# Order of the half-width expert matmuls: two experts in turn by matmul, or in turn by 1 MB unit

### What is the reference?

```python
def _hier_moe(x, ...):
    ...                                   # router: 2 of 16 experts for each token
    combine = jnp.sum(jax.nn.one_hot(expert_id, N_EXPERTS, dtype=jnp.float32) * weights[..., None], axis=1)
    h = jax.nn.silu(jnp.einsum('td,edf->etf', xt, w_gate)) * jnp.einsum('td,edf->etf', xt, w_up)
    h = h * combine.T[:, :, None].astype(h.dtype)
    return jnp.einsum('etf,efd->td', h, w_down).reshape(B, S, D)
# x: 256 x 2048, w_gate and w_up: 16 x 2048 x 512, w_down: 16 x 512 x 2048, all float32
```

### Which lines change?

In `gate_up`, and in the down product of all pairs but the last, the matmuls of one unit now follow each other: four of expert 0, then four of expert 1. The wait for a unit's landing stands ahead of its own four matmuls, and its release (`m_used`) at its own last one. The last quarter of the down product (`f = 3`) keeps the alternation by matmul, and so does the whole down product of the last pair (the branch `"last"`). The products, their operands and their number are the same.

```diff
@@ -510,17 +510,14 @@
                     pe.wait_ge(xg_out, 1 + q + m * 4)
                     for w in range(2):
                         for a in range(2):
-                            _, landed_, value = unit(4 * q + 2 * w + a)
+                            src, landed_, value = unit(4 * q + 2 * w + a)
+                            half = slice(a * SLOTS, (a + 1) * SLOTS)
                             pe.wait_ge(landed_, value)
-                        for kk in range(4):
-                            k = 4 * q + kk
-                            for a in range(2):
-                                src = unit(4 * q + 2 * w + a)[0]
-                                half = slice(a * SLOTS, (a + 1) * SLOTS)
+                            for kk in range(4):
+                                k = 4 * q + kk
                                 ins = pe.matmul(main[0][half, w, :], xg[:, k, half], src[:, kk * DE:(kk + 1) * DE],
                                                 start=(k == 0), stop=(k == KT - 1))
-                                if kk == 3:
-                                    ins.then_inc(m_used, 1)
+                            ins.then_inc(m_used, 1)
 
                 def put(c):
                     if fixed != 0:
@@ -576,24 +573,32 @@
                             last_scatter(d - 1, m)
                     last_scatter(len(pieces) - 1, m)
                     return
-                for f in range(DE // P):
+                def down(f, a, c):
+                    half = slice(a * SLOTS, (a + 1) * SLOTS)
+                    return pe.matmul(att[half, c, :], hT[:, f, half], unit(4 * QUADS + 2 * f + a)[0][:, c * 512:(c + 1) * 512],
+                                     start=(f == 0), stop=(f == DE // P - 1))
+
+                for f in range(DE // P - 1):
                     if f % 2 == 0:
                         pe.wait_ge(ht_out, 1 + f // 2 + m * 2)
                     for a in range(2):
                         _, landed_, value = unit(4 * QUADS + 2 * f + a)
                         pe.wait_ge(landed_, value)
-                    for c in range(4):
-                        if f == 0 and c == 2:
-                            pe.wait_ge(sc_free, 1 + m * 8)
-                        for a in range(2):
-                            src = unit(4 * QUADS + 2 * f + a)[0]
-                            half = slice(a * SLOTS, (a + 1) * SLOTS)
-                            ins = pe.matmul(att[half, c, :], hT[:, f, half], src[:, c * 512:(c + 1) * 512],
-                                            start=(f == 0), stop=(f == DE // P - 1))
-                            if c == 3:
-                                ins.then_inc(m_used, 1)
-                            elif f == DE // P - 1 and a == 1:
-                                ins.then_inc(y_ps, 1)
+                        for c in range(4):
+                            if f == 0 and a == 0 and c == 2:
+                                pe.wait_ge(sc_free, 1 + m * 8)
+                            ins = down(f, a, c)
+                        ins.then_inc(m_used, 1)
+                for a in range(2):
+                    _, landed_, value = unit(4 * QUADS + 2 * (DE // P - 1) + a)
+                    pe.wait_ge(landed_, value)
+                for c in range(4):
+                    for a in range(2):
+                        ins = down(DE // P - 1, a, c)
+                        if c == 3:
+                            ins.then_inc(m_used, 1)
+                        elif a == 1:
+                            ins.then_inc(y_ps, 1)
 
             for m in range(FIRST):
                 step(m)
```

### What did one profiled run look like?

How to read it: one execution, slowest core, us unless ns; L and a number is a source line. 1 busy time by engine, 2 the same in 40 slices (tenths; PEclk the granted TensorE clock), 3 DMA queues, 4 the chain that set the end, 5 groups by cost and what they waited for, 6 DMA issues and landing times.

```text
span 1342.5 us, 17750 instructions
## 1 busy us (share of the span) xinstructions
PE 1311.3 (98%) x7285; PEld 965.2 (72%) x7285; DVE 584.2 (44%) x757; ACT 483.3 (36%) x671; POOL 28.2 (2%) x49
## 2 busy tenths in 40 slices
PE   9999999999999999999999999999999999999894
PEld 8999989998888888888888888744354443544442
DVE  4387444546545645454555554615122021220207
ACT  4454344436465544454333433412121121211211
POOL 1000000400000000000100000000000000000000
PEclk9999999999999999999999999999999999999998
DMA  9767555545444445554556795799999999999995
GB/s 302 257 197 262 174 188 189 188 158 181 164 148 165 156 141 185 190 172 157 187 187 231 271 381 185 277 380 357 423 421 421 421 421 422 421 421 421 421 407 225
DMA packets 120462, 364.95 MB, mean 272 GB/s; under 512 B 11529, under 2 KB 17097, under 8 KB 96337
## 3 DMA queue, kind: packets, MB, share of 16 engines
q1 hardware_dynamic: 114080, 359.58, 72.1%
q10 hardware_dynamic: 6320, 4.49, 1.1%
HBM read 361.95 MB, written 2.10 MB: 271 GB/s over the span
## 4 chain that ended last, share of the span: by engine, by line
PE 89%; DMA 8%; DVE 2%; SPq 1%; ACT 0%; issue 0%; DVEq 0%
PE main L1119 19%; PE main L1121 19%; PE main L1120 19%; PE main L520 13%; PE att L591 6%; DMA mraw<-in_expert_w_down_dram 5%; PE att L474 4%; DMA mraw<-in_expert_w_up_dram 2%; PE att L1368 1%; DMA raw<-in_w_in_dram 1%; PE main L486 1%; PE main L487 1%; PE att L1351 1%; PE att L1387 1%; PE att L1383 1%; PE att L1338 0%
## 5 line engine op out<-in xcount | busy, mean ns | idle before, releaser
L1785 DVE TENSOR_TENSOR wlo<-raw,whi 128x2048 fp32r<-128x2048 f32 x134 | 308.1, 2299 | 353.9 <-ACT whi L1534 353.9
L1534 ACT ACTIVATE whi<-raw 128x2048 fp32r<-128x2048 f32 x134 | 256.1, 1912 | 413.5 <-PE main L1121 410.6
L520 PE MATMUL main<-mraw,xg 128*64 128x512 f32 x1024 | 225.5, 595 | 1.1 <-DMA mraw<-in_expert_w_up_dram 1.0
L1119 PE MATMUL main<-whi,xhi 128*128 128x512 f32 (+1 forms) x544 | 203.8, 375 | 0.0
L1121 PE MATMUL main<-whi,xlo 128*128 128x512 f32 (+1 forms) x544 | 201.7, 371 | 0.0
L1120 PE MATMUL main<-wlo,xhi 128*128 128x512 f32 (+1 forms) x544 | 201.5, 370 | 0.0
L520 PEld LDWEIGHTS main<-mraw,xg 128*64 128x64 f32 x1024 | 72.1, 137 | 137.1 <-issue 135.9
L1119 PE MATMUL main<-xhi,whi 128*128 128x256 f32 (+1 forms) x560 | 159.5, 285 | 1.0 <-DVE wlo L1917 0.5
L1120 PE MATMUL main<-xlo,whi 128*128 128x256 f32 (+1 forms) x560 | 158.4, 283 | 0.0
L1121 PE MATMUL main<-xhi,wlo 128*128 128x256 f32 (+1 forms) x560 | 158.4, 283 | 0.0
L1121 PEld LDWEIGHTS main<-whi,xlo 128*128 128x128 f32 x544 | 102.5, 188 | 17.6
(11 more groups left out here) (331 smaller groups left out, 1340.3 us busy)
## 6 DMA issues: line engine op xcount, KB each, us to landing
raw<-in_w_in_dram SPq DMA_DIRECT2D x95, 1024.0 KB, 5.0
mraw<-in_expert_w_gate_dram SPq DMA_DIRECT2D x64, 1024.0 KB, 19.1
mraw<-in_expert_w_up_dram SPq DMA_DIRECT2D x64, 1024.0 KB, 20.6
mraw<-in_expert_w_down_dram SPq DMA_DIRECT2D x64, 1024.0 KB, 17.3
raw<-in_w_branch_dram SPq DMA_DIRECT2D x24, 1024.0 KB, 5.1
raw<-in_w_out_dram SPq DMA_DIRECT2D x16, 1024.0 KB, 6.5
xin<-in_x_dram SPq DMA_DIRECT2D x4, 512.0 KB, 8.3
out_dram<-out_acc SPq DMA_DIRECT2D x8, 256.0 KB, 2.0
```

The source lines that it names most:

```text
L520: ins = pe.matmul(main[0][half, w, :], xg[:, k, half], src[:, kk * DE:(kk + 1) * DE], start=(k == 0), stop=(k == KT - 1))
L1119: pe.matmul(o, ah, bh, start=start, stop=False, skip_group_check=skip)
L1534: act.activation(whi[:, u % SPLIT, 0:n], raw[:, slot, 0:n], ACT.Copy).then_inc(hi_done, 1)
L1785: dve.tensor_tensor(wlo[:, u % SPLIT, 0:n], raw[:, slot, 0:n], whi[:, u % SPLIT, 0:n].bitcast(F32), ALU.subtract).then_inc(lo_done, 1)
```

### How fast was the old version?

| what | before |
|---|---|
| median of 3 runs | 1341.87 us (1341.77 to 1343.75) |
| the profiled execution's own time | 1344.68 us |
| its span in the trace | 1342.5 us |
| PE busy | 1311.3 us (98%), 7285 matmul instructions |
| PE waits of the gate, up and down products for landings | 1.0 us (L520) and 5.8 us (L591) |
| bytes moved | 364.95 MB, mean 272 GB/s |
| granted TensorE clock, mean | 0.995 |

### What happened to the run time?

New time over old: 1.0372, so slower.

The changed kernel takes 1392.57 us (median of 4 runs, 1391.8 to 1393.45) against 1342.38 us in the same session, a ratio of 1.0372 with a 95% interval of 1.036 to 1.0384: 50 us slower.

The account below looks back on a forecast made before the run. The prediction took PE to become the sole limit: 1341.9 us before, plus 235 us of lost overlap, less 8 us of waits for landings, gives 1569 us, with a range of 1535 to 1635 us.

Parts of the forecast that it names:

- lost overlap of the two halves: Experts' stage: eight instructions in a row go into one column half, so less runs side by side; 235 us on PE.
- each half-width instruction takes about 436 ns and that alternation hides half of it: Gate, up and down products: each instruction streams about 436 ns; alternating the two experts leaves 218 ns each.
- The weight load of 137 ns: Half-width matmuls of the experts: each instruction's weight load, 137 ns, is hidden too.
- only the last of a run can overlap the first of the next: Where runs meet: one instruction overlaps, so four runs take (32 - 3) x 0.436 = 12.64 us instead of 6.98.
- The term for a block of 32: Gate and up product: four runs of eight take 5.66 us more; four such blocks make 22.6 us a pair.
- that of the two last gate and up blocks: Last two of a pair's four gate and up blocks: each counted separately at 5.66 us more.
- that of the down product: Down product, all pairs but the last: six of eight runs change, 18.3 us instead of 10.5, or 7.8 more.
- The sum: Whole kernel, time added on PE: 8 x 22.6 + 7 x 7.8 = 235 us.
- the waits for landings would go: PE's waits for loads, 1.1 + 6.4 us, vanish as PE becomes the sole limit; 8 us taken off.
- the finer waits and releases would bring nothing: Experts' stage: the earlier releases buy nothing, since transfers are then ahead of PE.
- The way to the other side: Half-width f32 matmul costs 218 ns in any order; about 1339 us; chances 0.02 faster, 0.06 within 0.2%.
- none (1631): Where runs meet: no overlap at all, 8 x 27.9 + 7 x 10.5 = 297 us more, so 1631 us.

### Why was the prediction wrong in size?

The prediction said 1569 us, between 1535 and 1635; the changed kernel took 1392.57, against 1342.38 before. The direction and the mechanism, lost overlap of the two halves, were right; one step of it, how much still overlaps, was wrong, and with it the size.

The cause of the slowdown is the order of the matmuls. The kernel with the new order but joint waits and joint releases took 1392.25 us, as the changed one did with 1392.57. The two experts of a pair use the two column halves of the array (64 stationary columns each), the halves run side by side only while both have instructions, and with eight in a row on one half, one half stands empty for four of them at the start of each block, and the other for four at its end. A block of 32 then takes 4 + 24 / 2 + 4 = 20 steps of 429 ns where alternation takes 16.

- That each half-width instruction takes about 436 ns and that alternation hides half of it was right. The changed kernel's trace shows 429 ns between the starts of two instructions on the same half while the other is empty, and its first 1.72 us hold four starts where the kernel before has eight. The Trainium skill, TensorEngine Tiling (Array Packing), section Tiling Modes, says that tiles can execute weight loads and matmuls in parallel; the trace agrees, with 218 ns for each instruction in alternation against 429 alone. The weight load of 137 ns stayed hidden, also as foreseen: while one half runs alone, PE is busy for all of a 0.42 us window, and a load of 0.14 us runs beside it.
- The step that failed was "only the last of a run can overlap the first of the next". It is four: in the changed kernel the second expert's first matmul starts when the first expert's fifth of eight does (1.77 us into the block), while three more of the first wait. So next to nothing is lost where runs inside a block meet (0.06 us), and each block pays once, 4 x 0.429 = 1.72 us. The term for a block of 32 was put at 5.66 us and measured 1.88 (8.97 - 7.09); that of the two last gate and up blocks, which follow each other directly and so pay once together, at 2 x 5.66 = 11.3 and measured 2.11; that of the down product at 7.8 and measured 2.00. The sum was put at 235 us and is 61.
- That it is four whatever the length of a run is shown by two kernels. With runs of sixteen in gate and up, twelve instructions stood alone at each end of a block, a block of 32 took 12.29 us, and the kernel 1498.8 us. With runs of four the block took 7.14 us and the kernel 1343.8 us, a ratio of 1.0003 to the kernel before. That the waiting places belong to each half, and are not one list of at most five for both, is shown by the kernel with runs of four: both halves load two sets of weights each in the first 0.10 us of a block.
- That the loss sits at the ends of a block, and, but for 0.06 us a switch, not in the runs of eight themselves, is shown by a kernel with runs of 4, 8, 8, 8 and 4: 7.26 us a block and 1345.6 us in all, against 7.09 and 1342.9.
- That the waits for landings would go was right: 9.1 us of them before (the prediction reckoned with 7.5 us of waits, 6.8 of them for landings, and without the 2.3 of the last pair's down product), none after. They went although the addition was much smaller than forecast, because 7.8 us more a pair already puts PE (62.8 us a pair) above the landing of a pair's 24 units (59.4 us). The blocks' 61 us less 9.1, and less 1.7 for what the ten waits cost beyond their rows, give 50.2 us, as measured.
- That the finer waits and releases would bring nothing was right beside this order: 1392.57 us with them, 1392.25 without, as PE waited for no landing in either. No run has them with the alternation by single matmul. The median from issue to landing of the gate loads fell from 19.1 to 9.6 us, but it is 8.9 us with joint releases too, so it does not come from the finer ones.
- The way to the other side, that the order has no bearing on a half-width matmul (about 1339 us), was refuted by the 1392.25 us of the kernel with the new order alone.

The range from 1535 to 1635 us spanned one overlapped instruction (1569) or none (1631). It left out more than one, although nothing that was read from the profile before speaks of how far the sequencer runs ahead.

### What carries over to other kernels?

Where two half-width matmuls share the array, alternation need not be by single matmul: here runs of four MATMUL instructions (two f32 matmuls) per half cost 0.05 us a block, and runs of eight 0.17 us if the block begins and ends with a run of four, against 1.88 us without. Count what stands alone at the ends of each block, that is, at each place where a full-width matmul has to wait for both halves, and not at each switch. A busy share of PE cannot tell this, so look at starts per window. And before sizing a loss from a serialized order, ask how many instructions can be handed over ahead, and give the range room for a small queue.

### What did the runs show of the hardware?

With 64-column f32 matmuls of 512 columns, the starts fit an instruction stream that stops at an instruction for a half on which one streams and three wait. In the changed kernel the second half starts with the fifth instruction of a run of eight, and in the kernel with runs of sixteen with the thirteenth. The queue is inferred from these starts, and no run has other shapes. Across the halves, starts do not follow the order of the program: in the changed kernel the second expert's first matmul starts 1.77 us into the block (877.23 against 875.46 us), ahead of the sixth to eighth of the first expert, which stand before it in the program.

A matmul starts while weights are still being loaded. The Trainium skill, TensorE: Matmul & The Clock Gate, section Architectural detail: the array is 16× 32×32, not 1× 128×128, says that a matmul can begin before its weight load completes. The trace agrees: in the first 0.10 us of a block of the changed kernel one matmul and two weight loads run, and matmuls and weight loads are each busy for 0.09 us.
